# Normalized tiles transposed by DMAs on SyncE's queue in place of TensorE

## What was changed

The tag `tr` becomes a DMA on SyncE's queue that reads the normed tile and writes `hm` transposed; the transposes on TensorE, the identity matrix, the PSUM banks they took and the copies are gone, and so are the "T" units in attention's filler. Each `tr` now follows its `h` in the list. The loads of x for the second sequence and the parks move from SyncE's to GpSimd's queue (the return of parked blocks was there already). The first sequence's x loads of blocks 1 to 3, and two gain loads, stand later in the list. x loads and y stores get semaphores of their own.

```diff
     def turn_block(self, s, n, b):
         for T in range(4 * b, 4 * b + 4):
-            self.give(("T", s, n, T))
             self.put("tr", s, n, T)
...
-                if k:
-                    w.append(("T", T - 5))
-            out += [("need", b)] + w + [("put", "rs", s, 2, b), ("T", 4 * b - 1)]
+                w += [("W", T, 0), ("put", "h", s, 2, T - 4), ("put", "tr", s, 2, T - 4), ("W", T, 1), ("put", "sq", s, 2, T)]
+            out += [("need", b)] + w + [("put", "rs", s, 2, b)]
...
                 self.todo.append(("y" if n == "f" else "h", s, n, T))
+                if n != "f":
+                    self.todo.append(("tr", s, n, T))
...
     def build(self):
         self.put("setup")
         self.put("gain", 0, 1)
-        for b in range(4):
-            self.put("xload", 0, b)
-        self.put("gain", 0, "m")
+        self.put("xload", 0, 0)
         for part in range(4):
             self.norm_tiles(0, 1, 0, part)
         self.turn_block(0, 1, 0)
+        self.put("xload", 0, 1)
+        self.put("xload", 0, 2)
...
-            self.down(0, 1, 0, b, self.turns(0, 1, b + 1) if b < 3 else ((), (), (), ()))
+            if b < 3:
+                self.finish("tr", 0, 1, 4 * b + 7)
+            if b == 0:
+                self.put("xload", 0, 3)
+                self.put("gain", 0, "m")
+            self.down(0, 1, 0, b)
...
-            self.down(s, 2, 0, 0, [[("h", s, 2, T)] for T in range(12, 16)])
+            self.down(s, 2, 0, 0, [[("h", s, 2, T), ("tr", s, 2, T)] for T in range(12, 16)])
             self.gate_up(s, 2, 0, 2)
-            for T in range(12, 16):
-                self.unit(s, ("T", T), 0)
             self.down(s, 2, 0, 1)
...
-            self.down(s, 2, LAST, 1, self.turns(n, 1, 0))
+            self.finish("tr", n, 1, 3)
+            self.down(s, 2, LAST, 1)
...
 # sync_program
+                elif kind == "tr":
+
+                    _, s, n, T = tag
+                    b = T // 4
+                    w.wait_ge(*after("h", (s, n, T)))
+                    if n == 1 and s:
+                        w.wait_ge(*after("up", (s - 1, 2, LAST, b, 3)))
+                    elif n == "m":
+                        w.wait_ge(*after("up", (s, 1, LAST, b, 3)))
+                    elif n == 2:
+                        w.wait_ge(*after("pj", (s, b, 4)))
+                        w.wait_ge(*after("pe_v", (s, T)))
+                        w.wait_ge(*after("pe_u", (s, b, 3)))
+                    sp.dma_start_transpose(out=hm[:, :, T * 128:(T + 1) * 128], in_=hbuf[h_slot[(s, n, T)]][:]) \
+                        .then_inc(*tick("hm%d" % (T % 4), (s, n, T), 16))
...
 # pool_program
+                elif kind == "park":
+                    _, s, b = tag
+                    for T in range(4 * b, 4 * b + 4):
+                        for dh in range(2):
+                            w.wait_ge(*after("xadd", (s, 1, LAST, T, dh)))
+                        if s:
+                            w.wait_ge(*after("back%d" % T, s - 1))
+                        pool.dma_start(out=park_d[T * 128:(T + 1) * 128, :], in_=xtile(s, T)) \
+                            .then_inc(*tick("park%d" % T, s, 16))
+                elif kind == "xload" and tag[1] == 1:
+
+                    b = tag[2]
+                    for T in range(4 * b, 4 * b + 4):
+                        if b:
+                            w.wait_ge(*after("out%d" % (T - 4), 0))
+                        else:
+                            w.wait_ge(*after("pe_w", (0, 15, 1)))
+                        pool.dma_start(out=xtile(1, T), in_=x_d[S + T * 128:S + (T + 1) * 128, :]).then_inc(*tick("xin1_%d" % T, 0, 16))
...
 # tensor_program
-            def turn(s, n, T, b, k):
-                if k == 0:
-                    w.wait_ge(*after("mats", 0))
-                    w.wait_ge(*after("h", (s, n, T)))
-                    take(b, (copied_by(s, n, T), (s, n, T)))
-                bv = bank(b).bitcast(BF16).rearrange("p (c t) -> p c t", c=8)
-                ins = pe.transpose(out=bv[:, k, :], in_=hbuf[h_slot[(s, n, T)]][:, k * 128:(k + 1) * 128], identity=ident)
-                if k == 7:
-                    ins.then_inc(*tick("tr", (s, n, T)))
...
                         for T in range(4 * tb, 4 * tb + 4):
-                            w.wait_ge(*after(copied_by(s, which, T), (s, which, T)))
+                            w.wait_ge(*after("hm%d" % (T % 4), (s, which, T)))
...
 # vector_program
-            def copy_turned(s, n, T, b):
-                w.wait_ge(*after("tr", (s, n, T)))
-                bv = bank(b).bitcast(BF16).rearrange("p (c t) -> p c t", c=8)
-                dve.tensor_copy(out=hm[:, :, T * 128:(T + 1) * 128], in_=bv).then_inc(*tick("hmD", (s, n, T)))
...
                         if (s, n, T) in h_before:
-                            w.wait_ge(*after("tr", h_before[(s, n, T)]))
+                            s0, n0, T0 = h_before[(s, n, T)]
+                            w.wait_ge(*after("hm%d" % (T0 % 4), (s0, n0, T0)))
```

More of the change, by code:

```diff
@@ L68 @@
     matmul = transpose = activation = tensor_copy = tensor_tensor = scalar_tensor_tensor = op
-    tensor_scalar = tensor_reduce = reciprocal = memset = dma_start = wait_ge = then_inc = op
+    tensor_scalar = tensor_reduce = reciprocal = memset = dma_start = dma_start_transpose = wait_ge = then_inc = op
 NG = 6
@@ L84, in unit_size @@
         return 17 if unit[1] == 0 else 8
-    return {"U": 8, "C": 4, "Z": 4, "W": 8, "T": 8}[kind]
+    return {"U": 8, "C": 4, "Z": 4, "W": 8}[kind]
 def mm_cost(unit, k):
     kind = unit[0]
-    if kind == "C" or kind == "T":
+    if kind == "C":
         return 0.45
@@ L153, in down @@
             for tag in between[tt]:
-                if tag[0] == "tr":
-                    self.give(("T",) + tag[1:])
                 self.put(*tag)
@@ L189, in filler @@
                 T = 4 * b + k
-                w += [("W", T, 0), ("put", "h", s, 2, T - 4), ("W", T, 1), ("put", "sq", s, 2, T)]
-                if k:
-                    w.append(("T", T - 5))
-            out += [("need", b)] + w + [("put", "rs", s, 2, b), ("T", 4 * b - 1)]
+                w += [("W", T, 0), ("put", "h", s, 2, T - 4), ("put", "tr", s, 2, T - 4), ("W", T, 1), ("put", "sq", s, 2, T)]
+            out += [("need", b)] + w + [("put", "rs", s, 2, b)]
         return out
@@ L279, in unit @@
     def unit(self, s, it, k0):
-        if it[0] == "T":
-            self.late.add(("T", s, it[1]))
         if k0 == 0:
@@ L320, in finish @@
             self.put(*self.todo.pop(0))
[L322 to L326, removed]
     def build(self):
@@ L358, in build @@
             self.gate_up(s, 1, LAST, 2)
-            self.down(s, 1, LAST, 1, self.turns(s, "m", 0))
+            self.finish("tr", s, "m", 3)
+            self.down(s, 1, LAST, 1)
             self.put("park", s, 1)
@@ L362, in build @@
             self.gate_up(s, 1, LAST, 3)
-            self.down(s, 1, LAST, 2, self.turns(s, "m", 1))
+            self.finish("tr", s, "m", 7)
+            self.down(s, 1, LAST, 2)
             self.put("park", s, 2)
@@ L366, in build @@
             self.down(s, 1, LAST, 3)
-            self.put("gain", s, "f")
             order = [(b, c) for b in range(4) for c in range(5)]
@@ L381, in build @@
                     if j:
-                        self.finish("h", s, "m", 11)
+                        self.finish("tr", s, "m", 11)
                         self.push((s, "m", 3))
@@ L385, in build @@
                     self.pace(2, 1)
-                if j == 3:
-                    self.turn_block(s, "m", 2)
                 if j == 8:
-                    self.finish("h", s, "m", 15)
+                    self.finish("tr", s, "m", 15)
                 if j == 9:
-                    self.turn_block(s, "m", 3)
+                    self.put("gain", s, "f")
                     self.put("cs", s, 0)
@@ L468, in build @@
             self.gate_up(s, 2, LAST, 3)
-            self.down(n, 1, 1, 0, self.turns(n, 1, 1))
+            self.finish("tr", n, 1, 7)
+            self.down(n, 1, 1, 0)
             self.gate_up(n, 1, 0, 1)
@@ L476, in build @@
             self.put("xload", n, 3)
-            self.down(n, 1, 0, 1, self.turns(n, 1, 2))
+            self.finish("tr", n, 1, 11)
+            self.down(n, 1, 0, 1)
             self.gate_up(n, 1, 0, 2)
@@ L481, in build @@
             self.gate_up(n, 1, 1, 2)
-            self.down(n, 1, 0, 2, self.turns(n, 1, 3))
+            self.finish("tr", n, 1, 15)
+            self.down(n, 1, 0, 2)
             self.gate_up(n, 1, 0, 3)
@@ L510, in build_program @@
     gqk_d = dt_in("gqkT", [128, 2])
-    mats_d = dt_in("mats", [128, 384], BF16)
+    mats_d = dt_in("mats", [128, 256], BF16)
     ccsc_d = dt_in("ccsc", [128, 256], BF16)
@@ L521, in build_program @@
     tag_set = set(tags)
[L523 to L527, removed]
     def squared_by(s, n, T):
@@ L541, in build_program @@
         junk = sb("junk", [128, D], BF16)
-        mats = sb("mats_sb", [128, 384], BF16)
```

(64 more changed lines are left out.)

## What the kernel has to compute

```python
def rms_norm(x, g):
    return x * rsqrt(mean(x * x, axis=-1) + 1e-6) * g

def swiglu(h, w_gate, w_up, w_down):            # D = 1024, D_FF = 2752
    return (silu(h @ w_gate) * (h @ w_up)) @ w_down

# x: (16, 2048, 1024) float32
x = x + 0.5 * swiglu(rms_norm(x, ffn1_norm), ffn1 weights)
u = rms_norm(x, mix_norm) @ w_in                # 512 Fourier | 8x64 q | 2x64 k | 2x64 v
A = fourier_mixer(u[..., :512])                 # real part of a 2-D DFT, then a 128x128 map per group
B = attention(q, k, v)                          # q, k normed and rotated, softmax over 2048 keys
x = x + concat([A, B]) @ w_out
x = x + 0.5 * swiglu(rms_norm(x, ffn2_norm), ffn2 weights)
y = rms_norm(x, final_norm)
```

## Baseline

| | |
|---|---|
| median of 3 runs | 2790.31 us (2789.34 to 2790.6) |
| profiled execution, its own time | 2797.14 us |
| its span (slowest core) | 2795.2 us; cores 2782.0 to 2795.2 |
| TensorE matmul busy | 2693.9 us, 96% |
| VectorE, ScalarE, GpSimd busy | 1201.0 us (43%), 993.7 us (36%), 199.8 us (7%) |
| DMA | 164.25 MB in packets, mean 59 GB/s |

### Profiler output for the unedited kernel

The page is one execution under the profiler, slowest core; times in us unless marked ns, Lnnn a source line. Parts: engine busy times, 40 slices in busy tenths (PEclk is TensorE's granted clock), DMA queues, the critical chain, the costliest instruction groups (busy, mean ns, idle before and its releaser), DMA issues.

```text
span 2795.2 us, 38527 instructions; the slowest of 8 cores (2782.0 to 2795.2 us)
## 1 busy us (share of the span) xinstructions
PE 2693.9 (96%) x13048; PEld 1146.4 (41%) x13048; DVE 1201.0 (43%) x1762; ACT 993.7 (36%) x1311; POOL 199.8 (7%) x255
## 2 busy tenths in 40 slices
PE   5999999999999999999999999998999999999997
PEld 2444444433323444444444444444333334444443
DVE  2534334643223543433565433456332345334345
ACT  2211112578888311111332111136787872111113
POOL 1000000220111000000000000003101010000001
PEclk8999999999999999999999999999999999999998
DMA  8220223123120322203451321141133005022202
GB/s 209 41 49 20 46 46 94 38 71 73 46 73 16 74 59 46 40 14 56 106 150 49 74 46 26 20 128 54 26 73 99 24 13 91 1 46 46 46 1 121
DMA packets 45883, 164.25 MB, mean 59 GB/s; under 512 B 14528, under 2 KB 14912, under 8 KB 36736
## 3 DMA queue, kind: packets, MB, share of 16 engines
q0 software_dynamic: 15248, 93.99, 18.1%
q1 hardware_dynamic: 30448, 67.82, 7.1%
HBM read 209.36 MB, written 29.62 MB: 85 GB/s over the span
## 4 chain that ended last, share of the span: by engine, by line
PE 90%; ACT 3%; DVE 2%; issue 2%; DMA 2%; POOL 0%; SPq 0%; DVEq 0%; ACTq 0%; POOLq 0%
PE pp L1047 22%; PE pp L1024 21%; PE pp L1028 20%; PE pp L907 9%; PE pp L894 5%; PE pp L985 4%; PE pp L1061 2%; PE pp L920 2%; ACT arena L1182 1%; PE pp L951 1%; PE pp L962 1%; PE pp L882 1%; PE pp L1019 1%; DMA xs<-x 1%; DMA arena<-ffn_groups 1%
## 5 line engine op out<-in xcount | busy, mean ns | idle before, releaser
L1130 ACT ACTIVATE arena<-pp 128x512 f32<-128x512 f32 x352 | 210.0, 597 | 1456.8 <-PE pp L1024 1417.7
L1047 PE MATMUL pp<-arena 128*128 128x512 bf16 (+1 forms) x2816 | 664.6, 385 | 19.4 <-DVE xs L1347 17.1
L1024 PE MATMUL pp<-hm,arena 128*128 128x512 bf16 x2688 | 644.9, 383 | 5.0 <-DMA arena<-ffn_groups 3.4
L1028 PE MATMUL pp<-hm,arena 128*128 128x512 bf16 x2688 | 640.7, 382 | 0.0
L1333 DVE TENSOR_TENSOR arena<-pp,arena 128x512 bf16<-128x512 f32 x336 | 232.1, 691 | 863.7 <-PE pp L1028 847.3
L1347 DVE SCALAR_TENSOR_TENSOR xs<-pp,xs 128x512 f32<-128x512 f32 x768 | 508.2, 687 | 133.9 <-PE pp L1047 95.2
L1182 ACT ACTIVATE arena<-pp 128x1024 bf16<-128x1024 f32 x512 | 514.5, 1027 | 114.4 <-PE pp L894 70.3
L1047 PEld LDWEIGHTS pp<-arena 128*128 128x128 bf16 (+1 forms) x2816 | 274.6, 98 | 383.9 <-issue 99.3
L1024 PEld LDWEIGHTS pp<-hm,arena 128*128 128x128 bf16 x2688 | 263.5, 99 | 328.5 <-issue 26.7
L1028 PEld LDWEIGHTS pp<-hm,arena 128*128 128x128 bf16 x2688 | 264.5, 98 | 322.3 <-issue 14.0
L907 PE MATMUL pp<-arena 128*128 128x512 bf16 x1024 | 299.2, 384 | 0.6 <-ACT arena L1182 0.6
(11 more groups left out here) (92 smaller groups left out, 1129.1 us busy)
## 6 DMA issues: line engine op xcount, KB each, us to landing
arena<-ffn_groups POOLq DMA_DIRECT2D x60, 1024.0 KB, 16.8
xs<-x SPq DMA_DIRECT2D x32, 512.0 KB, 10.4
y<-xs SPq DMA_DIRECT2D x32, 512.0 KB, 3.0
park<-xs SPq DMA_DIRECT2D x24, 512.0 KB, 2.8
xs<-park POOLq DMA_DIRECT2D x24, 512.0 KB, 8.8
arena<-den SPq DMA_DIRECT2D x64, 128.0 KB, 2.8
xs<-rope SPq DMA_DIRECT2D x8, 512.0 KB, 7.0
xs<-csmat SPq DMA_DIRECT2D x2, 2048.0 KB, 13.2
```

Source lines behind the costliest of these rows:

```text
L1024: ins = pe.matmul(bank(q), lhsT=wg[:, d, ci * 128:(ci + 1) * 128], rhs=rhs(d), start=(d == 0), stop=(d == 7))
L1028: ins = pe.matmul(bank(q + 1), lhsT=wu[:, d, ci * 128:(ci + 1) * 128], rhs=rhs(d), start=(d == 0), stop=(d == 7))
L1047: ins = pe.matmul(bank(b), lhsT=ab[lo:128, ci, cols], rhs=wd[lo:128, ci, dh * 512:(dh + 1) * 512], start=(ci == 0), stop=(ci == n_c - 1))
L1130: act.activation(out=out, in_=bank(k % 2 * 2, 64 if half else 128), func=AF.Silu).then_inc(*tick("silu", tag[1:]))
```

## Measured

Change in run time: +0.46%.

The changed kernel takes 2803.53 us (median of 6 runs; lowest 2800.93) against 2790.45 us: ratio 1.0046, 95% interval 1.0029 to 1.0063. It is slower by about half a per cent. Some executions fell into a slower state of the chip, in which the cores of one die show a lower clock, and the ratios leave them out, but not a smaller slowing of the kernel before beside the experiments, where seven of its eleven other executions took 2808.2 to 2812.5 us and four 2788.3 to 2790.1.

The account below looks back on a forecast made before the run. The prediction took TensorE to bound the kernel, with 96% of the span matmul time. From 2790 us it took 82 us of gross gain and added 16 us of new costs, giving 2724 us, range 2696 to 2772.

Parts of the forecast that it names:

- The gross gain: TensorE's queue: 768 transposing matmuls, 62.3 us busy, and some 20 us of waits before them go; 82 us gained.
- 0.24 us for a matmul: Later blocks: four normed tiles are asked for every 104 matmuls of 0.24 us, 25 us.
- The price of one transposing DMA: SyncE's queue, one DMA per 256 KB tile: estimated to land in 3 to 6 us, judged from plain copies.
- The allowance for new waits: TensorE's new waits for transposing DMAs: 4 us at the start plus 10 us later.
- the start: First four tiles: DMA fully exposed, landing at about 33 us, 7 us later, partly hidden by a weight wait; cost 4 us.
- all later blocks: Later tiles, mostly issued several us ahead, and the second feed-forward's first blocks beside large weight loads: 10 us of new waits.
- GpSimd's additional issues: GpSimd's queue: additional DMAs at 0.57 us each delay a few rs steps, and waits for stored tiles can hold it; 2 us.
- The strongest way to slower: First feed-forward's eight blocks: DMAs of 10 us or more in series, TensorE waits 120 us, about 2830 us; slower: chance 0.11.

## Review

### Why the prediction was wrong

**The gross gain, 82 us: the right mechanism, with the work sized too high.** It said that the transposes' 62.3 us of work and some 20 us of waits around them would leave TensorE's queue. The waits went. TensorE's work fell by 53.3 us, from 2681.9 us on a core whose granted clock and span are typical of the kernel before to 2628.6; the 65.3 us between the two slowest cores come in part from a lower granted clock before (0.982 against 0.986). The 62.3 us are the length of the transposes' records, which overlap the matmuls beside them: only 45.9 us stood alone. (The forecast's 0.24 us for a matmul is such a length too; eight follow each other in 1.73 us, 0.216 us each, so that a block of 104 lasts about 22 us and not 25.)

**The price of one transposing DMA, 3 to 6 us: right only for a quiet DMA queue.** The median landed in 3.2 us. Beside weight loads, single DMAs held SyncE's queue for 13.96, 16.43, 28.91 and 30.34 us, and the slowest landed after 36.6 us. The estimate was made from plain copies, and asked what the transfer costs, not what it is queued with. A plain copy of 512 KB is 128 packets of 4096 bytes; a tile of 256 KB, transposed, is 1024 packets of 256 bytes, and each waits its turn behind one 8192-byte weight packet.

**The allowance for new waits, 14 of the 16 us that were added back: the step that failed.** It took 4 us for the start and 10 us for all later blocks, as if the price of a DMA on a quiet queue held everywhere. The start: the first gate matmul came at 46.65 us in place of 26.3, and the next group's at 53.59 in place of 37.83, 16 us later. The later blocks: TensorE waited 6.2, 27.7, 13.9 and 23.7 us, 71.5 us in all. So about 87 us stood where 14 were allowed, and the whole gain was spent: the kernel took 2803.53 us, 13 us more than before and not 66 less. The forecast did name the second feed-forward's first blocks, "where large weight loads share the DMA engines", but gave that sharing no price of its own.

**GpSimd's additional issues, 2 us: right or less.** With the second sequence's x loads and the parks moved to GpSimd's queue and the transposes left on TensorE, the kernel ran at a ratio of 0.9963 (0.992 to 1.0006) to the kernel before.

**The strongest way to slower, 10 us or more for each DMA in series, with a chance of 0.11:** the right direction by another road. The DMAs were not slow in general. In six of the 24 blocks of four tiles one held the queue for over 7 us beside weight loads; five of these kept TensorE waiting, for all of its 118.2 us, and the sixth (12.82 us, at 1348.58 us) was hidden.

The main cause of the outcome: 256-byte packets of the transposing DMAs take turns, one for one, with 8192-byte packets of the weight loads on the other queue, 41 in 2 us against 2012 alone, and TensorE waits for them at five places, for 118.2 us (some 20 us of that are the first norm, which stood there before too). It was shown by taking the overlap away: with only the second feed-forward's weight loads held until the tiles had landed, the kernel took 2761.57 us, 42 us less; with three more loads held, 2746.84 us. It was shown to be turns by packets: with weights in 1024-byte packets the transposing DMAs moved 335 packets in 2 us and not 41. The distance from 2746.84 to the predicted 2724 us has two parts in the trace. The work fell by 51.4 us and not by 62.3. And the idle time rose by 5.3 us where a fall of 4 was forecast (20 us of waits gone, 16 new); in it are the held weights' own waits, 17.1 us, and a remaining overlap with x loads, 5.4 us.

### What to carry to other kernels

Before a step on the critical path goes from an engine to a DMA, list what else is on the DMA engines in that moment, and price it in packets: its own packets for each DMA engine, times the length of one packet of the other queue. Here that is 64 packets per tile, each behind one of 0.62 to 0.72 us, 40 to 46 us as an estimate, against 3.2 us alone; the slowest tile took 36.6 us, as the weights ended before its turns did. So such a transfer lasts for its turns or until the large load is over, whichever comes first. Small-packet transfers that something waits for should be issued before large loads that nothing needs soon: issuing six weight DMAs of 1 MB some 18 us later, once in each sequence, was worth 42 us of 2803. And the work that a change takes off an engine is the time in which nothing else runs there, here 45.9 us, not the length of its records, 62.3 us.

### What the runs showed of the hardware

- A transposing DMA of a 128x1024 bf16 tile within SBUF is 1024 packets of 256 bytes (18 ns each alone, 31 ns beside the weights); alone it takes 1.25 us to issue and lands in 3.2 us. "Advanced Engine Details and Errata" of the Trainium skill, section "X-Bar Transpose (TRN2)", calls transposing DMAs as fast as regular ones; the median agrees (plain copies of 128 and 512 KB landed in 2.8 and 3.7 us), and beside 8192-byte packets such a DMA took up to 36.6 us; no plain copy of its size was measured there.
- Two queues with work take turns packet by packet: 38 to 38 and 41 to 41 in 2 us, and with small weight packets 299 + 36 to 335, counting even 4-byte packets as turns.
- Beside weight loads the issuing instruction itself was held (up to 30.34 us, median 1.25), and with it everything behind it on SyncE's queue.
